# One block for the mixers of a layer, and chunk products that leave a bank by one masked instruction of 512 columns

### What is the reference?

```python
for l in range(2):
    x = x + 0.5 * g1 * swiglu(modulate(rms_norm(x), sh1, sc1), w_ff1_in[l], w_ff1_out[l])
    z_a, z_b, z_c = split_cols(modulate(rms_norm(x), sh2, sc2) @ w_in[l], ...)
    o_a = rwkv7_mixer(z_a, ...)       # 4 heads of 64, two directions, a recurrence with a state
    o_b = mla_mixer(z_b, ...)         # attention: 8 heads, softmax over 256 keys
    o_c = retention_mixer(z_c, ...)   # 4 heads, two directions, decay by distance
    x = x + g2 * (concatenate([o_a, o_b, o_c]) @ w_out[l])
    x = x + 0.5 * g3 * swiglu(modulate(rms_norm(x), sh3, sc3), w_ff2_in[l], w_ff2_out[l])

# rwkv7_mixer, one step of the recurrence in each direction
sk = einsum('dbhvk,dbhk->dbhv', state, kk_t)
new = state * w_t - sk[..., None] * kka_t + v_t[..., None] * k_t
# and after it: (head_norm(y) * ln_g + ln_b + bonus) * g
```

### What was edited?

The functions `chunk_products`, `invert`, `read_out`, `finish` and `mixers` go, and a class `Mixers` takes their place. Its instructions stand in the same block as those of `LayerIn` (and of the `LayerOut` ahead of it in layer 2), behind them in each engine's queue, with semaphores alone between the parts; the stage's end comes once per layer. `Mixers` has 55 semaphores, and a few of the other classes are saved or shared. The first two score products of attention stand ahead of the last pair of input products; in attention, here and in the first block, a head's value products stand ahead of the next transposes. The rotation and the transposes for the products stand among attention's steps; the gates, the bonus and the retention decays among the inversion's; the normalisations and parts of the output projection in the read-out. Products of two kinds and two heads go to one bank and leave it by one instruction of 512 columns. In the inversion's last level only quarter blocks are multiplied.

```diff
-def chunk_products(nc, c, ps, cst, tables, proj, ret_values, b, slots, loaded, w_out):
-                    for i, (src, dst, _) in enumerate(kinds):
-                        for half in range(2):
...
-                            for pair in range(2):
-                                mm = pe.matmul(ps[2 * i + half][:, pair * P:(pair + 1) * P],
-                                               b[src][rows, 2 * d + pair, col], b[dst][rows, 2 * d + pair, col],
-                                               start=True, stop=True)
-                            mm.then_inc(made, 1)
...
-                            ve.tensor_tensor(b[res][:, g, 2 * half:2 * half + 2],
-                                             ps[2 * i + half][:, 0:2 * P].rearrange("p (a b) -> p a b", b=P),
-                                             mask, MUL).then_inc(masked, 1)
...
+class Mixers:
...
+        product_bank = lambda m: ps[(5, 6, 7, 1, 4, 0)[m % 6]]
...
+        def tensor_beside(pe):
...
+            scores(pe, 0)
+            scores(pe, 1)
...
+            for u in range(n_units + 5):
+                if 2 <= u < n_units:
+                    scores(pe, u)
+                if u >= 6 and u % 2 == 0:
+                    values((u - 6) // 2)
+                if 3 <= u < n_units + 3:
+                    turn(u - 3)
...
+                    for j in range(4):
+                        src, dst, _ = kinds[2 * i + j // 2]
+                        for half in range(2):
+                            rows, m = rows_of(half), 4 * g + 2 * i + half
+                            mm = pe.matmul(product_bank(m)[:, j * P:(j + 1) * P], src[rows, 2 * d + j % 2, col],
+                                           dst[rows, 2 * d + j % 2, col], start=True, stop=True)
+                            if j == 3:
+                                mm.then_inc(made, 1)
...
+            for g in range(3):
+                products(g)
+            turn_x(0)
+            turn_x(1)
+            products(3)
+            turn_x(2)
+            turn_x(3)
+            for n in range(steps + 1):
+                if n < steps:
+                    first(n)
+                if n >= 1 and n < steps:
+                    second(n - 1)
+                if 2 <= n < steps - 2:
+                    turn_x(n + 2)
...
+            for g in range(4):
+                for i in range(4):
+                    m, half = 4 * g + i, i % 2
+                    tri = cst["tri"][:, g // 2 + (2 if i >= 2 else 0)].unsqueeze(1).unsqueeze(1).broadcast_to([P, 2, 2, P])
+                    ve.wait_ge(made, m + 1)
+                    ve.tensor_tensor(kind_pairs[i // 2][:, :, g, 2 * half:2 * half + 2],
+                                     product_bank(m).rearrange("p (a b c) -> p a b c", a=2, b=2), tri, MUL)\
+                        .then_inc(masked, 1)
+                ve.wait_ge(masked, 4 * g + 2)
+                ve.tensor_tensor(off[:, g], abT[:, g], mask(g, 1), MUL).then_inc(offs, 1)
...
                 @block.tensor
                 def _(pe):
-                    enter.tensor(pe)
+                    enter.tensor(pe, mixed.tensor_beside)
+                    mixed.tensor(pe)
...
-        mixers(nc, c, ps, ring, cs, proj, tables, vec, xT, mod[:, 40:48], mix, dict(b), mark, w_out_slots, w_out_here[0:SIDE], I["w_out_2"][0])
```

More of the change, by code:

```diff
@@ L371, in mix @@
                     mm.then_inc(mixed, 1)
-                for u in range(len(units) + 4):
+                for u in range(len(units) + 5):
                     if u < len(units):
                         scores(u)
+                    if u >= 6 and u % 2 == 0:
+                        mix((u - 6) // 2)
                     if 3 <= u < len(units) + 3:
                         turn(u - 3)
-                    if u >= 5 and u % 2 == 1:
-                        mix((u - 5) // 2)
             @block.vector
@@ L417, in store @@
                     sc.activation(o[1], ps[6 + h % 2][o[0]:o[0] + HEAD, 0:T], ACT.Copy).then_inc(stored, 1)
-                for u in range(len(units) + 5):
+                for u in range(len(units) + 6):
                     if u < len(units):
@@ L1362, with __init__ @@
 class Dense:
-    def __init__(self, st, c, ring, ps, xT, hT, name, buffers=None, loaded=None):
+    def __init__(self, st, c, ring, ps, xT, hT, name, buffers=None, loaded=None, before=0):
         self.c, self.ps, self.xT, self.hT = c, ps, xT, hT
+        self.before = before
         sem = lambda k: st.sem(f"{name}_{k}")
         self.slots = [ring[:, u * BLK * P:(u + 1) * BLK * P] for u in range(SLOTS)]
-        self.loaded = loaded or [sem(f"loaded{u}") for u in range(SLOTS)]
+        self.loaded = loaded
         self.panel_done, self.bank_free, self.silu_done = (sem(k) for k in ("panel_done", "bank_free", "silu_done"))
@@ L1535, in panels @@
     def panels(self):
-        return [(self.slots[u], self.loaded[u], 48) for u in range(SLOTS)]
+        return [(self.slots[u], self.loaded[u], self.before + 48) for u in range(SLOTS)]
     def pe_add(self, pe, q, x, nk, n, panels, norm=None, m=0, ready=None):
@@ L1602, in __init__ @@
             sem(k) for k in ("side_done", "rows_out", "turned", "added", "vec_here", "small_here", "acc_step", "sums_made"))
-        x_squared, x_folded, x_summed, x_rooted = (sem(k) for k in ("x_squared", "x_folded", "x_summed", "x_rooted"))
+        x_squared, x_folded, x_summed, x_rooted = (
+            None if l else sem(k) for k in ("x_squared", "x_folded", "x_summed", "x_rooted"))
         rows = st.sb("rows", [P, 3, 2 * P])
@@ L2725, in invert, with out_bank @@
-def invert(nc, c, ps, cst, b, x):
-    abT, xt, t1, off = b["abT"], b["xt"], b["t1"], b["off"]
-    with Stage(nc, "inverse") as st:
-        levels = (cst["level_fwd"], cst["level_bwd"])
-        x_made, offs, t1_made, t1_copied, made, updated, x_turned = (
-            st.sem(n) for n in ("x_made", "offs", "t1_made", "t1_copied", "made", "updated", "x_turned"))
-        mask = lambda g, k: levels[g // 2][:, k].unsqueeze(1).broadcast_to([P, 4, P])
-        bank = lambda i, j: ps[i][:, j * P:(j + 1) * P]
-        quad = lambda i: ps[i].rearrange("p (a b) -> p a b", b=P)
+def out_bank(ps, q):
+    return ps[4 + q // 2][:, q % 2 * T:(q % 2 + 1) * T]
@@ new lines, in __init__ @@
+        full, low_rows, high_rows = slice(0, P), slice(0, HEAD), slice(HEAD, P)
+        halves = lambda g: (low_rows, high_rows) if g // 2 == 0 else (high_rows, low_rows)
+        levels = (cst["level_fwd"], cst["level_bwd"])
+        mask = lambda g, n: levels[g // 2][:, n].unsqueeze(1).broadcast_to([P, 4, P])
+        part = lambda i, j: ps[i][:, j * P:(j + 1) * P]
+        quad = lambda i: ps[i].rearrange("p (a b) -> p a b", b=P)
+        order = [(0, 0), (1, 1), (0, 1), (1, 0)]
+        head = lambda half, pair: slice((2 * pair + half) * HEAD, (2 * pair + half + 1) * HEAD)
@@ new lines, in __init__, with sync @@
+        read_bank = lambda n, half: ps[((0, 2), (1, 5))[n][half]]
+        early_bank = lambda q: ps[(6, 5)[q % 2]]
+        mean_bank, sum_bank = (ps[0], ps[4]), (ps[1], ps[3])
+        normed = (y, ret_y)
+        def sync(sp):
+            for j, (slot, done, count) in enumerate(zip(slots, (enter.in_done, enter.shifted, enter.value_made,
+                                                                enter.value_made), (12, 9, NT, NT))):
+                sp.wait_ge(done, count)
+                sp.dma_start(slot, w_out[j]).then_inc(loaded[j], 16)
@@ new lines, in scores @@
+        def scores(pe, u):
+            h, t = units[u]
+            if t == 0 and h % 2 == 0:
+                pe.wait_ge(enter.q_ready, h // 2 + 1)
+            if u >= 4:
+                pe.wait_ge(exped, u - 3)
+            else:
+                pe.wait_ge(*((enter.in_out, 10), (enter.value_out, NT), (enter.in_out, 11), (enter.in_out, 12))[u])
+            pe.matmul(score_bank(u)[:, 0:T], b["q"][:, h, t * P:(t + 1) * P], b["k"][:, h], start=True, stop=True)\
+                .then_inc(scored, 1)
@@ new lines, in exponent, with scalar_beside, scalar, turn_out @@
+        def exponent(sc, u):
+            sc.wait_ge(lowest, u + 1)
+            if u >= 4:
+                sc.wait_ge(turned, u - 3)
+            sc.activation(prob[:, u % 4], score_bank(u)[:, 0:T], ACT.Exp, bias=low[:, u % 4:u % 4 + 1],
+                          accum_out=tot[:, u % 4:u % 4 + 1]).then_inc(exped, 1)
+        def scalar_beside(sc):
+            exponent(sc, 0)
+            exponent(sc, 1)
+        def scalar(sc):
+            def turn_out(u):
+                h, t = units[u]
+                sc.wait_ge(turned, u + 1)
+                if u >= 4:
+                    sc.wait_ge(mixed, h - 1)
+                sc.activation(probT[:, h % 2, :, t * P:(t + 1) * P],
+                              turn_bank(u)[:, 0:T].rearrange("p (j n) -> p j n", n=P), ACT.Copy).then_inc(copied, 1)
+            def store(h):
+                sc.wait_ge(mixed, h + 1)
```

(169 more changed lines are left out.)

742 lines of the change are left out of this document (344 added, 398 removed).

### What does the profiler show before the change?

How to read it: one execution, slowest core, us unless ns; L and a number is a source line. 1 busy time by engine, 2 the same in 40 slices (tenths; PEclk the granted TensorE clock), 3 DMA queues, 4 the chain that set the end, 5 groups by cost and what they waited for, 6 DMA issues and landing times. The chain is left out here.

```text
span 2899.8 us, 30821 instructions
## 1 busy us (share of the span) xinstructions
PE 2433.2 (84%) x12640; PEld 1695.8 (58%) x12640; DVE 831.5 (29%) x1546; ACT 410.8 (14%) x880; POOL 20.8 (1%) x21
## 2 busy tenths in 40 slices
PE   8988877566666556567999989999999999899998
PEld 5864742111121111115888858788888886687887
DVE  5345632000010001004342445430144333544001
ACT  2123020000000000002001334110010022432000
POOL 0000000000000000000000000000000000100000
PEclk9998979877778888878999999999999999889999
DMA  9711769999999999999873210285388521104430
GB/s 370 298 52 53 293 246 426 428 428 427 429 428 427 428 428 427 427 428 396 313 259 123 93 59 1 84 345 206 140 314 300 215 73 37 59 1 203 147 129 15
DMA packets 74914, 721.71 MB, mean 249 GB/s; under 512 B 8624, under 2 KB 11696, under 8 KB 13232
## 3 DMA queue, kind: packets, MB, share of 16 engines
q1 hardware_dynamic: 74800, 720.09, 61.4%
HBM read 719.01 MB, written 1.05 MB: 248 GB/s over the span
## 5 line engine op out<-in xcount | busy, mean ns | idle before, releaser
L1522 PE MATMUL bank<-pool 128*128 128x256 f32 x2720 | 595.7, 380 | 7.9 <-ACT pool L1449 7.9
L1522 PEld LDWEIGHTS bank<-pool 128*128 128x128 f32 x2720 | 516.1, 191 | 83.5 <-issue 14.0
L1114 PE MATMUL bank<-pool,moe_x_cur 128*32 128x512 f32 x1792 | 264.5, 726 | 141.5 <-DMA pool<-in_w_expert 141.1
L1554 PE MATMUL bank<-trunk_proj,pool 128*128 128x256 f32 x1408 | 306.4, 379 | 0.0
L1554 PEld LDWEIGHTS bank<-trunk_proj,pool 128*128 128x128 f32 x1408 | 266.6, 190 | 36.6 <-issue 0.8
L1114 PEld LDWEIGHTS bank<-pool,moe_x_cur 128*32 128x32 f32 x1792 | 54.4, 121 | 333.8 <-DMA pool<-in_w_expert 227.3
L1130 PE MATMUL bank<-pool,moe_hidT 128*32 128x512 f32 x896 | 153.2, 821 | 76.3 <-DMA pool<-in_w_expert 67.2
L1732 PE MATMUL bank<-pool 128*128 128x256 f32 x672 | 147.5, 379 | 0.0
L1282 DVE TENSOR_TENSOR moe_hid<-bank,moe_silu 128x512 f32<-128x512 f32 x16 | 11.1, 692 | 450.6 <-ACT moe_silu L1238 450.6
L1732 PEld LDWEIGHTS bank<-pool 128*128 128x128 f32 x672 | 127.5, 190 | 19.8 <-issue 2.6
L1130 PEld LDWEIGHTS bank<-pool,moe_hidT 128*32 128x32 f32 x896 | 29.4, 133 | 180.7 <-DMA pool<-in_w_expert 111.5
(11 more groups left out here) (547 smaller groups left out, 2486.0 us busy)
## 6 DMA issues: line engine op xcount, KB each, us to landing
pool<-in_w_expert SPq DMA_DIRECT2D x168, 2048.0 KB, 35.7
pool<-in_w_ff SPq DMA_DIRECT2D x132, 1024.0 KB, 6.9
pool<-in_w_ada SPq DMA_DIRECT2D x66, 1024.0 KB, 6.5
moe_more<-in_w_expert SPq DMA_DIRECT2D x24, 2048.0 KB, 35.9
pool<-in_w_in SPq DMA_DIRECT2D x40, 1024.0 KB, 4.9
pool<-in_w_mod SPq DMA_DIRECT2D x24, 1024.0 KB, 7.2
pool<-in_w_out SPq DMA_DIRECT2D x10, 1024.0 KB, 10.5
pool<-in_small SPq DMA_DIRECT2D x2, 2560.0 KB, 13.2
```

The source lines that it names most:

```text
L1114: mm = pe.matmul(ps[b][quarter[g], :], x_cur[:, u], w[:, b, g], start=u == 0, stop=u == up_panels - 1)
L1522: mm = pe.matmul(self.ps[p % 3][:, j * T:(j + 1) * T], w[:, j * KD + k], self.hT[:, k], start=k == 0, stop=k == KD - 1)
L1554: mm = pe.matmul(self.ps[3 + q % 2][:, 0:T], w, x[:, k], start=k == 0, stop=k == nk - 1)
```

### What were the times without the change?

| what | us |
|---|---|
| time, median of 3 runs (lowest to highest) | 2902.6 (2889.51 to 2904.64) |
| the profiled execution, its own time | 2901.57 |
| its span in the trace | 2899.8 |
| TensorE matmul busy, share of the span | 2433.2, 84% |
| VectorE busy, share | 831.5, 29% |
| ScalarE busy, share | 410.8, 14% |
| layer 2: last input product ends | 2459.0 |
| layer 2: attention | 2467.7 to 2495.0 |
| layer 2: products | 2496.1 to 2512.0 |
| layer 2: inversion | 2513.9 to 2570.4 |
| layer 2: read-out | 2571.8 to 2621.2 |
| layer 2: finish | 2622.9 to 2644.4 |
| layer 2: first product of the update | 2645.6 |
| layer 1: last input product ends, first product of the update | 1693.3, 1868.9 |

### What was expected?

The prediction took five blocks per layer, run one after the other, as the chain. Terms 21 + 12 + 49 + 62 + 10 = 154 us per layer save about 22 and 32 us, giving 2848 us, range 2824 to 2874.

### Faster or slower?

Run time went down by 1.7%.

The kernel takes 2849.94 us (median of 4 runs, 2847.46 to 2852.95) against 2900.69 us before (median of 4): a ratio of 0.9832, 95% interval 0.9801 to 0.9862, or 50.75 us less. The profiled execution took 2847.46 us, its span is 2845.7 us. On the page, TensorE's matmuls are busy for 2386.9 us (84%), VectorE for 823.0 us (29%), ScalarE for 412.3 us (14%).

A forecast was written before the change was run, and what follows sets the result against it.

The forecast's parts named there:

- Read-out and finish together 62 us, from 72.6: Layer's last parts: 72.6 us becomes 62 with sums, output parts and retention normalisation laid into the gaps.
- The inversion 49 us, attention 21, products 12: Per layer: inversion 49 us instead of 56.5, attention 21 from 27.3, rotation, transposes and products' masks 12.
- One seam of about 10 us, at 0.065 us for each semaphore: Each layer's one remaining seam: clearing 125 to 140 semaphores takes 10 us; seams alone give 4 to 6 us.
- The wide mask is worth only 1 us per layer: Masks on the products: 16 instructions of 512 columns take about 9.8 us, against 10.7 for 32.
- The way to slower, TensorE at half clock through the inversion: Thin attention work keeps the inversion's clock at half: some 45 us more per layer, about 2935 us; slower: chance 0.03.
- Attention's value products ahead of the next transposes: In attention, value products no longer wait for the copy just made; with its earlier start, 27.3 us becomes about 21.

### Why the time was right, and which of its terms was not

The largest single cause of the gain is the order of two kinds of products in the read-out, and the forecast did not see it. With the 64-row products with the state put behind the 128-row ones, and nothing else changed, the kernel before fell from 2902.13 to 2880.78 us; with them put back between the others, the changed kernel rose from 2849.94 to 2870.35 us. That is 20 to 21 of the 51 us. With attention's new order as well, the kernel before came to 25.8 us less, about half of the gain. The other half came with the merged block. Work across the seams is the larger part of it: with two meetings of the engines put back into each layer, ahead of the products and of the read-out, the changed kernel took 2865.48 us, 15.5 more. Attention's new order alone brought 3.1 us. The remaining 12 or so (50.75 less 20.4, 15.5 and 3.1, if they add up) were not isolated: the missing seam ahead of attention against the longer one at the end, the normalisations under the read-out, and the smaller blocks of the inversion's last level.

The forecast was 2848 us and the kernel took 2849.94; that it came so close is luck in part, since its misses cancelled. Term by term, with layer 2's trace:

- **Read-out and finish together 62 us, from 72.6.** This step failed. They take 49.7 us. The forecast laid sums and output parts into the gaps of a read-out that kept its own length, and took the low clock (0.74 to 0.83) as a thing given. The trace before showed the cause: 64-row and 128-row products in turns, 0.36 us from one pair of instructions to the next, so that the eight products (16 instructions in the trace) of one right-hand side took 2.91 us; sorted they take 1.58. At full clock the order is worth 5.8 us in a layer (40.9 to 35.1 us). The rest of its price is the clock: in layer 2 of the kernel before it stood at 0.50, the level of 1.2 GHz, from 2598 to 2610 us, behind such pairs, and the read-out took 49.0 us; with the products sorted there too, it stayed at 1.00 behind them and the read-out took 35.1 us.
- **The Trainium skill on this.** The page TensorEngine Tiling (Array Packing), section Key Properties, says that a change of the tiling mode drains TensorE. The trace fits that: sorting saves 1.33 us with 6 changes fewer, 0.22 us for each. That a drain is what takes this time was not measured.
- **The inversion 49 us, attention 21, products 12.** They take 53.0, 22.4 and 13.7 us, 7 more in sum. The steps of 2.22 us were right; the opening was not, since its transposes wait for GpSimd's part of the matrix, the last one for 2.43 us, and its first steps run at a clock of 0.57 (2480 to 2484 us).
- **One seam of about 10 us, at 0.065 us for each semaphore.** Right: 9.62 us with 124 semaphores and 10.33 with 134, where the kernel before had 6.14 with 69 and 8.78 with 106 (the forecast took about 110); the slope from the first to the last is 4.19 us over 65 semaphores. Two terms were missing: the input products are 2.4 us longer by the work moved between them, and the update behind the seam starts at half clock, with 6.2 us in place of 3.5 for its first 16 instructions.
- **The wide mask is worth only 1 us per layer.** Right in kind: with two instructions of 256 columns in place of one of 512, VectorE's stretch grew by 0.6 us and the time did not (2847.99 us).
- **The way to slower, TensorE at half clock through the inversion.** It did not happen: the granted clock is 0.91 to 1.00 in the 20 us stretches of the inversion. The clock did fall in the read-out: where the two meetings had been put back, the clock fell to 0.53 behind the one ahead of the read-out.
- **Attention's value products ahead of the next transposes.** Right for the stage, which shrank by 4.3 us in layer 1 in the kernel before; but the next stage then took 19.2 us in place of 17.7 in that execution, and only 3.1 us reached the end (interval 0.6 to 7).

### What carries over to other kernels?

Read the order of row counts on TensorE before its busy share: products of 64 and of 128 rows in turns cost 0.2 to 0.3 us at each change here, and sorted they brought two fifths of the gain with a few edited lines. Price a merged block by what it keeps from waiting and by the clock behind each meeting, and remember that its semaphores are still cleared at the end, now in one longer seam with TensorE at half clock behind it. When a summed forecast hits, compare it term by term: here a term missed by 12 us and others by 7 and 5 the other way.

### What did the runs show of the hardware?

- A change between 64-row and 128-row products costs 0.2 to 0.3 us: 1.33 us for 6 changes fewer in a right-hand side (2.91 against 1.58 us), and 3.3 us for 12 fewer in reading the state out (11.0 us in layer 1 of the kernel before, 7.7 with the products sorted).
- TensorE's clock can fall to half while the engine shows as fully busy. In the changed kernel with the pairs put back, the stretch 1806 to 1810 us had 4.00 us of 4.00 busy at a clock of 1.00, and the next two had 0.51 and 0.50. It is not certain to fall: layer 1 of the kernel before ran the same pairs at 1.00 (1816 to 1844 us), and with attention's new order layer 2's read-out ran at full clock as well (40.9 us). What decides it was not tried.
- Clearing semaphores between two blocks costs about 0.065 us for each, with all engines waiting: TensorE stood idle for 6.14, 8.78, 9.62 and 10.33 us at seams that clear 69, 106, 124 and 134.
